# Reversing the column order of one product form in a two-block float32 kernel

**Profile.** The page is one execution under the profiler, slowest core; times in us unless marked ns, Lnnn a source line. Parts: engine busy times, 40 slices in busy tenths (PEclk is TensorE's granted clock), DMA queues, the critical chain, the costliest instruction groups (busy, mean ns, idle before and its releaser), DMA issues.

```text
span 3119.2 us, 45296 instructions
## 1 busy us (share of the span) xinstructions
PE 3099.6 (99%) x16368; PEld 2659.7 (85%) x16368; DVE 1839.2 (59%) x2369; ACT 1465.8 (47%) x2274; POOL 719.0 (23%) x746
## 2 busy tenths in 40 slices
PE   8999999999999999999999999999999999999999
PEld 7888888888888888888888888889888888888887
DVE  5676655555555567665555555567686555555554
ACT  5454544444345545454453444552565434444443
POOL 1422241231411143042314150115030101001010
PEclk9999999999999999999999999999999999999999
DMA  6534565655655554455556465657433555555554
GB/s 241 189 142 164 189 219 189 219 189 188 219 189 211 192 187 152 164 182 213 192 188 219 185 219 189 224 213 275 171 120 142 189 199 189 195 192 188 189 188 162
DMA packets 66640, 598.04 MB, mean 192 GB/s; under 512 B 14320, under 2 KB 24816, under 8 KB 31424
## 3 DMA queue, kind: packets, MB, share of 16 engines
q1 hardware_dynamic: 54912, 588.17, 51.7%
q10 hardware_dynamic: 11184, 5.49, 0.7%
q0 software_dynamic: 400, 2.44, 0.2%
HBM read 577.93 MB, written 18.15 MB: 191 GB/s over the span
## 4 chain that ended last, share of the span: by engine, by line
PE 95%; DVE 2%; DMA 1%; ACT 1%; issue 1%; ACTq 0%; DVEq 0%
PE bank L671 93%; DMA urow<-us 1%; PE bank L783 1%; DVE w_lo L1723 1%; PE bank L942 0%; ACT w_hi L1209 0%; PE bank L831 0%; DVE sb L2243 0%; DMA par<-params 0%; DMA u<-urow 0%; DVE w_lo L1717 0%; DVE gbuf L2208 0%; DVE ks L2186 0%; ACT act_hi L1559 0%; DVE act_lo L2216 0%
## 5 line engine op out<-in xcount | busy, mean ns | idle before, releaser
L671 PE MATMUL bank<-xg,w_hi 128*128 128x512 f32 (+1 forms) x4256 | 1434.4, 385 | 1.7 <-issue 1.7
L671 PE MATMUL bank<-xg,w_lo 128*128 128x256 f32 (+1 forms) x4064 | 1142.8, 281 | 0.0
L671 PEld LDWEIGHTS bank<-xg,w_hi 128*128 128x128 f32 x4256 | 789.6, 188 | 168.4 <-issue 2.3
L1717 DVE TENSOR_TENSOR w_lo<-raw,w_hi 128x1024 fp32r<-128x1024 f32 x512 | 668.1, 1341 | 439.4 <-ACT w_hi L1220 439.1
L1220 ACT ACTIVATE w_hi<-raw 128x1024 fp32r<-128x1024 f32 x512 | 514.0, 1052 | 634.4 <-PE bank L671 634.4
L671 PEld LDWEIGHTS bank<-xg,w_lo 128*128 128x128 f32 x4064 | 765.4, 188 | 0.9
L671 PE MATMUL bank<-w_hi,act_hi 128*128 128x512 f32 x1920 | 752.5, 392 | 0.2 <-issue 0.2
L671 PE MATMUL bank<-w_hi,act_lo 128*128 128x512 f32 x1920 | 747.7, 389 | 0.0
L671 PE MATMUL bank<-w_lo,act_hi 128*128 128x512 f32 x1920 | 747.2, 389 | 0.0
L1723 DVE TENSOR_TENSOR w_lo<-raw,w_hi 128x1024 fp32r<-128x1024 f32 x510 | 626.0, 1234 | 170.4 <-ACT w_hi L1209 169.4
L1209 ACT ACTIVATE w_hi<-raw 128x1024 fp32r<-128x1024 f32 x514 | 514.4, 1052 | 174.8 <-PE bank L671 147.6
(11 more groups left out here) (346 smaller groups left out, 2014.9 us busy)
## 6 DMA issues: line engine op xcount, KB each, us to landing
raw<-stream SPq DMA_DIRECT2D x260, 2048.0 KB, 7.7
stabs<-ssm_tabs SPq DMA_DIRECT2D x8, 1176.0 KB, 9.7
rdo<-stabs SPq DMA_DIRECT2D x8, 768.0 KB, 7.3
ssm_bc<-smat SPq DMA_DIRECT2D x8, 640.0 KB, 11.7
raw<-stream SPq DMA_DIRECT2D x4, 1024.0 KB, 8.6
stabs<-ssm_f SPq DMA_DIRECT2D x8, 512.0 KB, 10.8
drv<-stabs SPq DMA_DIRECT2D x8, 512.0 KB, 5.6
trig<-stabs SPq DMA_DIRECT2D x8, 408.0 KB, 5.9
```

The lines of the kernel that those rows point to most:

```text
L671: return pe.matmul(o, a, b, start=start, stop=stop, skip_group_check=True)
L1717: dve.tensor_tensor(flat_lo[j][:, 1024 * h:1024 * h + 1024], flat_raw[r][:, 2048 * j + 1024 * h:2048 * j + 1024 * h + 1024], flat_hi[j][:, ...
```

**Starting point.**

| | before |
|---|---|
| time, median of 3 runs | 3118.84 us (3118.07 to 3119.42) |
| span of the profiled execution | 3119.2 us |
| TensorE matmul (PE) busy | 3099.6 us, 99% |
| TensorE weight load (PEld) busy | 2659.7 us, 85% |
| VectorE (DVE) busy | 1839.2 us, 59% |
| ScalarE (ACT) busy | 1465.8 us, 47% |
| GpSimd (POOL) busy | 719.0 us, 23% |
| mean granted TensorE clock | 0.998 |

**Reference program.**

```python
for l in range(DEPTH):                       # DEPTH = 2
    h = rms_norm(x, attn_norm[l])
    proj = h @ w_in[l]
    ...                                      # three attention mixers
    x = x + mixed @ w_o[l]
    h = rms_norm(x, mlp_norm[l])
    x = x + jnp.square(jax.nn.relu(h @ w_up[l])) @ w_down[l]     # width 8192
...
# second block, one layer: w_in, window attention + S5 scan, w_out, then again
h_res = h_res + jnp.square(jax.nn.relu(h2 @ w_up[l])) @ w_down[l]
```

**Modification.** In `paired_row` the moving operand's innermost dimension, the 256 columns of each half, is read with a step of -1, and the output's innermost dimension is written with a step of -1. Each column of the result therefore lands where it did before. The order of the two halves, the stationary operands, the number of instructions, all waits and all other functions stay as they are.

```diff
             def paired_row(b, j, k):
 
                 o = bank[b][:, 0:2 * S].rearrange("p (e n) -> p e n", e=2)
-                mm(o, hi[j][:, k, :], xg[:, :, k, META:], k == 0, False)
-                return mm(bank[b][:, 0:S], lo[j][:, k, :], xg[:, 0, k, META:], False, k == KT - 1)
+                mm(o[:, :, ::-1], hi[j][:, k, :], xg[:, :, k, META:][:, :, ::-1], k == 0, False)
+                return mm(o[:, 0, ::-1], lo[j][:, k, :], xg[:, 0, k, META:][:, ::-1], False, k == KT - 1)
```

**Forecast.** The prediction took TensorE's distance between matmul starts to bound the kernel. With no instruction, column, byte or wait changed and step -1 streaming like +1, its sum was 0 us, giving 3119 us, range 3105 to 3300.

**After the run.** New time over old: 1.0045, so close to no change.

| | before | after |
|---|---|---|
| time, median | 3118.80 us (3118.07 to 3119.42) | 3134.01 us (3127.91 to 3134.31) |
| ratio to before | 1 | 1.0045, 95% interval 1.0033 to 1.0057 |
| span of the profiled execution | 3119.2 us | 3126.1 us |
| mean granted TensorE clock in it | 0.998 | 1.000 |

The kernel became slower by 0.45%, about 15 us. The profiled execution after happened to take 3127.91 us, the lowest of its four, so the two spans differ by only 6.9 us.

What follows compares the result with a forecast made beforehand.

Steps and rivals of the forecast that it cites:

- What bounds the kernel: Whole kernel: TensorE holds 95% of the chain that ended last, so only the distance between matmul starts counts.
- The size of the base: Paired tiles: a pair costs 0.350 us, so the 3,872 pairs take about 1,355 us, 43% of the span.
- The step that failed: Moving operand of paired matmuls: a break in addresses is nearly free, so step -1 streams like +1, 0 us.
- the likeliest case: Whole kernel: time within 0.2% of before, 3119 us, given 0.55.
- The term left open: Paired matmuls: some nanoseconds per pair, gain or loss; 5 ns would be 19 us.
- a small loss per matmul: Paired matmuls: each a little slower, no size given; about as much chance as the 15% for the half-rate loss.
- The strongest rival: Paired matmuls: descending reads or writes at half rate, each pair paying 0.350 us again, about 4474 us; chance 15%.

**Why the prediction was half right.**

- **The cause.** The change made the kernel slower, 3134.01 us against 3118.80 us, because TensorE now reads its moving columns backwards; what costs in that is that successive pieces of 16 bytes (four columns) come in descending order. A pair of paired matmuls (one of 512 columns, one of 256) went from 350.0 to 354.1 ns between starts, and 4.1 ns x 3,872 pairs = 15.9 us, which covers the difference of 15.2 us. With the read alone reversed the kernel took 3134.01 us beside 3119.52 us of before; with the write alone reversed it took 3119.45 us. With the pieces of 16 bytes in descending order and the columns inside them ascending, it took 3135.27 us beside 3119.21 us; the other way round, 3119.12 us.

- **What bounds the kernel: right.** The prediction held that TensorE sets the end, so that any change in the distance between matmul starts goes straight into the time. The largest three matmul forms that the diff doesn't touch kept their busy times to within 0.1 us (752.5 us for the largest), and the loss per pair times the number of pairs is the loss in the median. Nothing hid it.

- **The size of the base: right.** It put a pair at 0.350 us from six starts of one tile, and all pairs of the trace give 350.0 ns.

- **The step that failed.** It argued that a wide matmul with one run of 512 columns costs 0.226 us, a paired one with two runs of 256 about 0.23 us, that a break in the address sequence is thus nearly free, and that a step of -1 should therefore stream like a step of +1. The premise holds in the runs: with the columns cut into blocks of 4 and turned inside each block, a pair has 192 runs and the kernel takes 3119.12 us beside 3119.21 us. The rows that it was read from could not carry it, though. Over all pairs the two distances are 226.9 and 231.7 ns, and 4.8 ns on 3,872 pairs is 19 us, more than the loss that came; no run shows what those 4.8 ns are. And the conclusion doesn't follow. A break and a direction are different things, and, as the prediction itself says, no row of the kernel before had a descending operand. In place of the 0 ns that it put in the sum for the direction, the runs showed 4.1 ns a pair. So the likeliest case was given as no change, 3119 us, where the time rose by 0.45%.

- **The term left open.** The prediction left "some nanoseconds per pair" open either way, 19 us at 5 ns, and gave 0.35 to slower, about 0.15 of it to a small loss per matmul, the case that came. The 5 ns is near the 4.1 ns measured, but it was worked out from no row, so that is luck. The range of 3105 to 3300 us held the time, though most of it was there for losses that didn't come.

- **The strongest rival: wrong.** It held that reading or writing in descending order at half the rate would take about 4474 us. The reversed kernel streams its pairs at 350.0 / 354.1 = 0.988 of the old rate.

- **What it depends on.** Not on the write in runs of 256 columns, and not on the number of runs: with read and write reversed inside blocks of 64 columns (12 runs a pair) the kernel took 3134.24 us, as much as reversed in runs of 256 (3 runs). Not on the sign of the innermost step: reversed inside blocks of 4 it took 3119.12 us. It depends on the order of the pieces: with the columns ascending inside blocks of 4 and the blocks descending it took 3135.27 us, but with blocks of 64 descending and the columns ascending inside them only 3120.51 us, where before took 3119.52 us and the distance of a pair stayed at 350.0 ns.

- **Two rules beside the runs.** The page "SBUF — State Buffer" of the Trainium skill, section on the DMA port swizzle, says that SBUF has lines of 16 bytes and that successive accesses within a line run at full bandwidth. The runs agree as far as they go: the order of the four columns within 16 bytes costs nothing (3119.12 us beside 3119.21 us). The page "PSUM — Partial Sum Buffer" of the Trainium skill, section Specifications, says that any access pattern that isn't contiguous slows matmuls significantly. If a step of -1 counts as such a pattern, the measurement differs: the write reversed alone took 3119.45 us beside 3119.52 us. Patterns that leave out columns were not run.

- **What stays open.** The distance behind the matmul of 512 columns grew by 2.5 ns and that behind the one of 256 columns by 1.6 ns. Whether that is a share for each column, or for each matmul with something on top, wasn't separated, nor was the size of the piece between 16 and 256 bytes at which the loss ends. No run wrote pieces of 16 bytes in descending order, with the columns ascending inside them, beside an ascending read; that writes cost nothing was run for whole runs of 256 columns. Why the read is slower is open: no run shows what happens inside.

**What to carry to other kernels.**

Where TensorE is busy 99% of the span, look for a change's worth in the distance between matmul starts: a few nanoseconds on thousands of matmuls are a time that can be measured, and one that durations of pipelined matmuls don't show directly. In such a kernel, read the moving operand in ascending order; if an order must be reversed, try it on the PSUM side, which cost nothing here. When no row of a profile has the property that a change brings in, a row with a property that only looks like it is weak evidence.

**What the runs showed of the hardware that was not expected.**

A backward step isn't slow as such: a step of -1 inside 16 bytes cost 0.0 ns a pair, blocks of 256 bytes in descending order 0.0 ns, and descending pieces of 16 bytes 4.1 ns out of 350.0 ns.

The two profiled executions differ in one wait and in the granted clock behind it, and the two explain most of the gap between 6.9 and 15.2 us. Stretches of TensorE before and then after (start:end us, length, busy us with instruction counts for PE, PEld, DVE, ACT, POOL; granted clock, DMA share, GB/s):

```profile
2120.00:2130.00 10.00, 8.85 (x73) 8.63 (x72) 3.09 (x4) 2.29 (x3) 4.42 (x6) 1.00 0.93 358
2130.00:2133.00 3.00, 1.64 (x14) 1.64 (x15) 2.96 (x8) 0.08 (x1) 0.00 (x0) 0.98 0.41 119
2133.00:2143.00 10.00, 10.00 (x48) 10.00 (x48) 9.90 (x15) 2.32 (x3) 6.85 (x6) 0.50 0.75 224
```

```profile
2120.00:2130.00 10.00, 9.98 (x84) 9.79 (x83) 9.90 (x15) 2.01 (x2) 7.17 (x6) 1.00 0.98 394
2130.00:2133.00 3.00, 3.00 (x29) 3.00 (x28) 0.97 (x2) 0.00 (x0) 2.48 (x4) 1.00 0.98 412
2133.00:2143.00 10.00, 10.00 (x87) 10.00 (x85) 6.75 (x12) 4.29 (x5) 2.06 (x4) 1.00 0.94 313
```

The wait, in the timeline before:

```profile
2131.36 2.30 PE L671 MATMUL bank<-u,drv 128*128 128x68 f32 x16 [2.51 <-DMA u<-urow]
```

Before, TensorE stood idle for 2.51 us, waiting for a DMA in the scan of the second block, and soon after ran 10 us at a granted clock of 0.50, the 1.2 GHz level: 48 matmuls where the execution after did 87 at 1.00, the 2.4 GHz level. By these rows ten microseconds at half the clock lose about 5 us of work; with the wait that is an estimate of 7.5 us, of the 8.3 us by which 6.9 us falls short of 15.2 us. The execution after has no such wait. This isn't the change's doing: executions of the kernel before with a mean clock of 1.000 took 3110.77 to 3113.97 us (four, on two chips), and the one after that had it took 3127.91 us, 14 to 17 us more. So a single profile can hide half of a small loss, and the per-matmul distance shows it in full.
